# The mixer takes over the setup block: rows load tile by tile, and the first projections begin on half of the columns

## The chip, the cores and the metric

The kernel runs on one core of a Trainium2 chip. Five engines work side by side, each from its own list of instructions: PE (matrix products and transposes), DVE (VectorE, element by element), ACT (ScalarE, functions), POOL (GpSimd) and SP (SyncE, which here only issues loads). They wait for each other through semaphores. The metric is the device time of one execution in microseconds (us); a measurement is a median of several.

## The reference

One layer of a hybrid encoder works on 2048 rows of 1024 numbers, with 16 learned "meta" rows ahead of them.

```
h = rmsnorm(concat(meta, x), norm_mix)
a_lin, a_gate, pb, cb, cc, cx, g_a, g_b, g_c = split(h @ w_in)
u   = layernorm(causal_dwconv31(a_lin * sigmoid(a_gate)) + conv_b)
y_a = silu(u) @ w_conv_out
y_b = pool_mixer(pb)                          # trailing means over 2, 4, 8, 16 rows
y_c = (cb * causal_dwconv3(cc * cx)) @ w_sc_out
x   = x + (sigmoid(g_a)*y_a + sigmoid(g_b)*y_b + sigmoid(g_c)*y_c) @ w_out
x   = x + hier_moe(rmsnorm(x))                # 32 experts, 2 for each row
out = rmsnorm(x)[16:]
```

All of it is in float32. Each product of two matrices is made as three products of rounded parts: a number is split into a high part and the small rest, its low part.

## The kernel before, in words

The program has blocks, one after the other, each begun and ended by a barrier over all engines: `setup`, `mixer`, the output projection with the router, the experts, and the last sum and norm. The change touches `setup` and the beginning of `mixer`.

`setup` loads small parameters, turns them by transposes on PE into a form with one channel for each partition (`conv_taps`, `chan`), and normalizes and turns the 16 meta rows. It also issues, from SP, loads whose results only the mixer needs: the gains `g_mix`, the first 512 rows of `x` as one load, the first four weight units, and the two parts of `wo_raw`.

`mixer` goes over the 2048 rows in four chunks (`ch`) of 512. A chunk begins with its rows normalized. On ACT, `square_row` sums the squares of each of the four tiles of 128 rows and `rows_sqrt` takes the root; on DVE, `norm_rows` scales the four tiles; on PE, `turn` transposes a tile by eight transposes; ACT's `turned_high` writes the high half (`h_hi`), DVE's `turned_low` the low half (`h_lo`), each in two pieces for a tile. Columns of `h_hi` and `h_lo` are rows of the input; in the first chunk 16 columns for the meta rows lie ahead of the 512, and a projection there runs in two halves of 264 columns.

Weights come as 60 units for each chunk, of 512 KB in most cases, through four buffers (`RING`). SP loads a unit (`MixWeights.load`), ACT casts its high part (`split`), POOL subtracts to get the low part (`w_lo`, semaphore `lo_made`), and PE multiplies. A unit on all 512 or 528 columns is 24 or 48 matmuls. The lists of all engines are written out in a fixed order, so an instruction waits behind everything ahead of it on its engine.

In the first chunk the first two units (`unit_a(0, 0, 0)` and `unit_a(0, 0, 1)`) give the linear part and the gate of the first 128 channels. After both, ACT takes the sigmoid of the gate and DVE begins with the 31 taps of the convolution.

## Time and profile before

| | |
|---|---|
| median of 3 runs | 2250.25 us (2247.67 to 2254.03) |
| the profiled execution's own time | 2251.29 us |
| its span, from the first to the last instruction | 2249.6 us |
| PE busy | 2016.5 us, 90% of the span |
| DVE busy | 1589.8 us, 71% |
| POOL busy | 960.7 us, 43% |
| ACT busy | 804.7 us, 36% |
| mean granted clock of PE | 0.958 |

The span is what the timeline covers; the own time also holds what lies around it. Busy shares are means over stages of different kinds, so they do not tell what a stage waits for; the rows further down are taken from single stages. In a row, the text in square brackets is the idle time of the engine ahead of the instruction and what ended it. SPq and ACTq are issues of loads on those queues; PEld is the weight load of PE, which runs beside its matmuls.

### The profile page before, as it was taken

What the parts mean: (1) busy time and instruction counts of PE and PEld (TensorE: products, weight loads), DVE (VectorE), ACT (ScalarE), POOL (GpSimd) and SP (SyncE); (2) the same over time, 40 slices, a digit from 0 to 9 for tenths busy, and PEclk for the clock granted to TensorE, in tenths of its full rate; (3) what the DMA queues carried; (4) which work ended last, traced back from release to release, by engine and by line L of the source; (5) the groups of instructions that cost most, each with busy time, mean ns of one, the idle gap of its engine ahead of it and who ended that gap; (6) DMA issues with size and microseconds to landing.
All of it is one profiled execution on the core that took longest, in us unless ns stands there. A gap on an engine that the chain in (4) does not pass through costs nothing. (4 is left out here: it accounts for less than half of the span.)

```text
span 2249.6 us, 29900 instructions
## 1 busy us (share of the span) xinstructions
PE 2016.5 (90%) x9598; PEld 1663.8 (74%) x9599; DVE 1589.8 (71%) x2179; ACT 804.7 (36%) x1111; POOL 960.7 (43%) x682
## 2 busy tenths in 40 slices
PE   4999999999999999999999986999579999999910
PEld 4998888878788877888877875888457877777700
DVE  3988755997756997667998443555557677688747
ACT  3222342223342223342222223222246565577622
POOL 2446444445454455444445422333344344433400
PEclk9999999999999999999999997999789999999965
DMA  5323334423335323334323315447157678789668
GB/s 155 122 84 94 92 103 143 119 83 93 96 93 163 96 87 93 97 94 131 90 87 93 105 53 180 150 150 260 54 167 261 229 251 275 265 285 320 247 237 355
DMA packets 363163, 346.07 MB, mean 154 GB/s; under 512 B 19156, under 2 KB 326512, under 8 KB 361024
## 3 DMA queue, kind: packets, MB, share of 16 engines
q1 hardware_dynamic: 337968, 293.00, 40.4%
q0 software_dynamic: 16128, 34.39, 4.3%
q10 hardware_dynamic: 8976, 17.47, 2.1%
q8 instruction: 58, 0.95, 0.2%
q14 instruction: 33, 0.27, 0.0%
HBM read 303.09 MB, written 62.14 MB: 162 GB/s over the span
## 5 line engine op out<-in xcount | busy, mean ns | idle before, releaser
L497 POOL TENSOR_TENSOR w_lo<-raw,w_hi 128x1024 fp32r<-128x1024 f32 (+1 forms) x240 | 643.5, 2683 | 679.6 <-ACT w_hi L394 679.6
L158 PE MATMUL ps_mix<-h_hi,w_hi 128*128 128x512 f32 (+1 forms) x1696 | 635.3, 375 | 1.4 <-DVE h_lo L520 1.4
L159 PE MATMUL ps_mix<-h_lo,w_hi 128*128 128x512 f32 (+1 forms) x1696 | 635.5, 375 | 0.0
L160 PE MATMUL ps_mix<-h_hi,w_lo 128*128 128x512 f32 (+1 forms) x1696 | 632.6, 373 | 0.0
L538 DVE SCALAR_TENSOR_TENSOR acc<-u,conv_taps,acc 128x512 f32<-128x512 f32 x480 | 536.3, 1158 | 1.3
L158 PEld LDWEIGHTS ps_mix<-h_hi,w_hi 128*128 128x128 f32 x1696 | 319.3, 188 | 65.4 <-issue 1.9
L159 PEld LDWEIGHTS ps_mix<-h_lo,w_hi 128*128 128x128 f32 x1696 | 318.9, 188 | 61.5 <-issue 1.9
L160 PEld LDWEIGHTS ps_mix<-h_hi,w_lo 128*128 128x128 f32 x1696 | 319.8, 189 | 58.8
L394 ACT CAST w_hi<-raw 128x1024 fp32r<-128x1024 f32 (+1 forms) x240 | 240.4, 1003 | 244.9 <-PE ps_mix L160 244.9
L1500 DVE TENSOR_TENSOR w_lo<-w_raw,w_hi 128x1024 fp32r<-128x1024 f32 x128 | 150.8, 1220 | 40.4 <-ACT w_hi L1447 39.5
L158 PE MATMUL ps_moe<-w_hi,xg_hi 128*128 128x512 f32 x392 | 160.2, 409 | 20.3 <-DVE xg_lo L1554 15.5
L160 PE MATMUL ps_moe<-w_hi,xg_lo 128*128 128x512 f32 x392 | 156.2, 399 | 0.0
L159 PE MATMUL ps_moe<-w_lo,xg_hi 128*128 128x512 f32 x392 | 155.9, 398 | 0.0
L1447 ACT CAST w_hi<-w_raw 128x1024 fp32r<-128x1024 f32 x128 | 124.3, 1045 | 21.2 <-PEq L864 21.2
L158 PE MATMUL ps_out<-wo_hi,m_hi 128*128 128x512 f32 x256 | 106.5, 416 | 27.3 <-POOL m_lo L974 21.7
L1399 POOL DMA_INDIRECT y<-y_sb,y_place x54 | 70.8, 1312 | 85.5 <-issue 58.0
L158 PEld LDWEIGHTS ps_moe<-w_hi,xg_hi 128*128 128x128 f32 x392 | 74.4, 190 | 42.3 <-DVE xg_lo L1554 15.8
L974 POOL TENSOR_TENSOR m_lo<-m_raw,m_hi 128x1024 fp32r<-128x1024 f32 x16 | 38.1, 2382 | 154.3 <-ACT m_hi L1023 154.3
L160 PE MATMUL ps_out<-wo_hi,m_lo 128*128 128x512 f32 x256 | 102.1, 399 | 0.0
L159 PE MATMUL ps_out<-wo_lo,m_hi 128*128 128x512 f32 x256 | 101.6, 397 | 0.0
L1380 POOL DMA_INDIRECT xg<-hf,now x50 | 61.7, 1233 | 62.8 <-PE ps_moe L1589 25.5
L160 PEld LDWEIGHTS ps_moe<-w_hi,xg_lo 128*128 128x128 f32 x392 | 74.2, 189 | 17.8
(254 smaller groups left out, 2988.6 us busy)
## 6 DMA issues: line engine op xcount, KB each, us to landing
raw<-in_w_in SPq DMA_DIRECT2D x192, 512.0 KB, 3.8
w_raw<-in_w SPq DMA_DIRECT2D x128, 512.0 KB, 5.6
wd_raw<-in_w SPq DMA_DIRECT2D x32, 1024.0 KB, 7.2
y<-y SPq DMA_DIRECT2D x16, 1024.0 KB, 8.1
rows<-in_x SPq DMA_DIRECT2D x4, 2048.0 KB, 10.4
raw<-in_w_sc_out SPq DMA_DIRECT2D x32, 256.0 KB, 2.9
raw<-in_w_conv_out SPq DMA_DIRECT2D x16, 512.0 KB, 3.4
merged<-m ACTq DMA_DIRECT2D x4, 2048.0 KB, 11.7
```

What stands on the lines that cost most here:

```text
L158: pe.matmul(out, w_hi, x_hi, start=start, stop=False)
L159: pe.matmul(out, w_hi, x_lo, start=False, stop=False)
L160: return pe.matmul(out, w_lo, x_hi, start=False, stop=stop)
L394: act.copy(w_hi[s][:, 0:ks, :], raw[s][:, 0:ks, :]).then_inc(hi_made, 1)
L497: pool.tensor_tensor(w_lo[s][:, 0:ks, :], raw[s][:, 0:ks, :], w_hi[s][:, 0:ks, :].bitcast(F32), ALU.subtract).then_inc(lo_made, 1)
L538: dve.scalar_tensor_tensor(out=acc[:, i, :], in0=src, scalar=conv_taps[:, k, i:i + 1], in1=acc[:, i, :], op0=ALU.mult, op1=ALU.add).then_i ...
L974: pool.tensor_tensor(m_lo[s % 2][:, :, :], m_raw[s % 4][:, :, :], m_hi[s % 2][:, :, :].bitcast(F32), ALU.subtract).then_inc(m_lo_done, 1)
L1380: pool.indirect_dma_start(out=xg[:, i, :], out_offset=None, in_=hf, in_offset=bass.IndirectOffsetOnAxis(ap=now[:, 0:1], axis=0), bounds_ch ...
L1399: pool.indirect_dma_start(out=y, out_offset=bass.IndirectOffsetOnAxis(ap=place[i][:, 0:1], axis=0), in_=y_sb[:, i, :], in_offset=None, bou ...
L1447: act.copy(w13_hi[p][:, k, :], w13_raw[p][:, k, :]).then_inc(w13_hi_done[p], 1)
L1500: dve.tensor_tensor(w13_lo[p][:, k, :], w13_raw[p][:, k, :], w13_hi[p][:, k, :].bitcast(F32), ALU.subtract).then_inc(w13_split[p], 1)
```

## The change

`setup` is gone, and its work stands at the beginning of the mixer's own lists. The barrier between the two goes with it. SP now issues the first 512 rows as four loads, each with its own semaphore, the first of them ahead of everything else; between them stand the meta rows, the gains and weight unit 0. The six small parameter loads are issued by ACT. The norms of the first chunk are made in two parts: tiles 0 and 1 with the meta rows, then tiles 2 and 3. PE projects the first 264 columns of units 0 and 1 (meta rows and the first 248 rows) between the transposes of the later tiles, and their other 264 columns after the last tile. ACT casts unit 0 after the first root, unit 1 after the second, and units 2 and 3 after the high halves of tile 3. The scratch tensors of the old setup lie over `m`, which is written much later. The later chunks keep their order.

```diff
+        at = place()
         m = sb("m", [P, KD, TC])
+        tap_rows, param_rows = over("tap_rows", at, [P, P]), over("param_rows", at + 512, [32, P])
+        mrow, junk = over("meta_rows", at + 1024, [N_META, D]), over("meta_squares", at + 1024 + 4 * D, [N_META, D])
...
-        def rows_bank(t, q):
-            return (0, 6)[t % 2] + q
+        def rows_bank(ch, t, q):
+            return ((0, 6) if ch else (4, 6))[t % 2] + q
 
         @block.sync
         def _(sp):
+            def first_rows(t):
+                sp.dma_start(rows[:, t, :], x_v[:, t, :]).then_inc(first_loaded[t], 16)
+
+            first_rows(0)
+            sp.dma_start(mrow[:, :], meta).then_inc(meta_loaded, 16)
+            first_rows(1)
+            sp.dma_start(g_mix[:, :], norm_mix.to_broadcast([P, D])).then_inc(gains, 16)
+            weights.load(sp, 0)
+            first_rows(2)
+            first_rows(3)
+            for n in range(1, RING):
+                weights.load(sp, n)
+            for k in range(2):
+                sp.dma_start(wo_raw[:, k, :], w_out.rearrange("a (k p) n -> p (a k) n", p=P)[:, k, :]).then_inc(wo_loaded[k], 16)
...
-            act.wait_ge(rows_loaded, 16)
-            for t in range(4):
-                square_row(0, t)
-            rows_sqrt(0)
-            for n in range(RING):
-                split(n)
-            for t in range(4):
-                turned_high(0, t)
+            def first_square(t):
+                act.wait_ge(first_loaded[t], 16)
+                if t:
+                    act.wait_ge(first_squares, t if t == 1 else t + 1)
+                act.activation(squared[:, :, :], rows[:, t, :].rearrange("p (a n) -> p a n", a=2), ACT.Square,
+                               accum_out=ms_first[:, t + 1:t + 2]).then_inc(first_squares, 1)
+
+            def first_sqrt(part, of):
+                act.wait_ge(first_step, (1, 3)[part])
+                act.activation(ms_first[:, of], ms_first[:, of], ACT.Sqrt).then_inc(first_root, 1)
+
+            act.dma_start(tap_rows[0:CONV_K * KC, :], conv_w.rearrange("a k (c p) -> (a k c) p", p=P)).then_inc(params_loaded, 16)
+            for at, src, n in ((0, conv_b, KC), (4, conv_ln_g, KC), (8, conv_ln_b, KC), (12, pool_scale, KD)):
+                act.dma_start(param_rows[at:at + n, :], src.rearrange("a (c p) -> (a c) p", p=P)).then_inc(params_loaded, 16)
+            act.dma_start(param_rows[20:32, :], sc_w.rearrange("a k (c p) -> (a k c) p", p=P)).then_inc(params_loaded, 16)
+            act.wait_ge(made, 1)
+            first_square(0)
+            act.wait_ge(meta_loaded, 16)
+            act.activation(junk[:, :], mrow[:, :], ACT.Square, accum_out=ms_first[0:N_META, 0:1]).then_inc(first_squares, 1)
+            first_square(1)
+            first_sqrt(0, slice(0, 3))
+            split(0)
+            first_square(2)
+            first_square(3)
+            turned_high(0, 0)
+            turned_high(0, 1)
+            first_sqrt(1, slice(3, 5))
+            split(1)
+            turned_high(0, 2)
+            turned_high(0, 3)
+            split(2)
+            split(3)
...
+            def first_mean(part, of):
+                dve.wait_ge(first_squares, (3, 5)[part])
+                dve.tensor_scalar(ms_first[:, of], ms_first[:, of], 1.0 / D, EPS, ALU.mult, ALU.add).then_inc(first_step, 1)
+
+            def first_rstd(part, of):
+                dve.wait_ge(first_root, part + 1)
+                dve.reciprocal(rstd_first[:, of], ms_first[:, of]).then_inc(first_step, 1)
+                dve.wait_ge(first_step, (2, 4)[part])
+
+            def first_norm(t):
+                dve.scalar_tensor_tensor(out=rows[:, t, :], in0=rows[:, t, :], scalar=rstd_first[:, t + 1:t + 2],
+                                         in1=g_mix[:, :], op0=ALU.mult, op1=ALU.mult).then_inc(rows_normed, 1)
+
+
+            dve.memset(u[:, :, 0:UC - N_META], 0.0)
+            first_mean(0, slice(0, 3))
+            first_rstd(0, slice(0, 3))
+            dve.wait_ge(gains, 16)
+            first_norm(0)
+            dve.scalar_tensor_tensor(out=mrow[:, :], in0=mrow[:, :], scalar=rstd_first[0:N_META, 0:1],
+                                     in1=g_mix[0:N_META, :], op0=ALU.mult, op1=ALU.mult).then_inc(first_normed, 1)
+            first_norm(1)
+            first_mean(1, slice(3, 5))
+            dve.wait_ge(params_turned, 1)
+            dve.tensor_copy(conv_taps[:, :, :], ps[:, 3, 0:CONV_K * KC].rearrange("p (k c) -> p k c", c=KC)).then_inc(params_read, 1)
+            dve.tensor_copy(chan[:, :], ps[:, 3, 128:160]).then_inc(params_read, 1)
+            dve.wait_ge(meta_turned, 1)
+            dve.tensor_copy(h_hi[:, :, 0:N_META], meta_cols).then_inc(meta_hi_made, 1)
+            dve.wait_ge(meta_hi_made, 1)
+            dve.tensor_tensor(h_lo[:, :, 0:N_META], meta_cols, h_hi[:, :, 0:N_META].bitcast(F32),
+                              ALU.subtract).then_inc(meta_ready, 1)
+            turned_low(0, 0)
+            turned_low(0, 1)
+            first_rstd(1, slice(3, 5))
+            first_norm(2)
+            first_norm(3)
+            turned_low(0, 2)
+            turned_low(0, 3)
+            dve.wait_ge(params_read, 2)
...
+            def half_with_context(n, bank, q):
                 hi, lo = weights_of(n)
-                for q in range(2):
-                    at = slice(q * WH, (q + 1) * WH)
-                    last = group(ps[:, bank + q, 0:WH], hi, lo, range(KD), h_hi[:, :, at], h_lo[:, :, at])
-                last.then_inc(tile_done, 1)
+                at = slice(q * WH, (q + 1) * WH)
+                return group(ps[:, bank + q, 0:WH], hi, lo, range(KD), h_hi[:, :, at], h_lo[:, :, at])
...
-            for t in range(4):
-                turn(0, t)
+            pe.wait_ge(made, 4)
+            pe.wait_ge(params_loaded, 6 * 16)
+            n = CONV_K * KC
+            pe.transpose(ps[:, 3, 0:n], tap_rows[0:n, :], ident[0:n, 0:n])
+            pe.transpose(ps[:, 3, 128:160], param_rows[:, :], ident[0:32, 0:32]).then_inc(params_turned, 1)
+            turn(0, 0)
+            pe.wait_ge(first_normed, 1)
+            for k in range(KD):
+                last = pe.transpose(ps[:, 1, k * N_META:(k + 1) * N_META], mrow[:, k * P:(k + 1) * P],
+                                    ident[0:N_META, 0:N_META])
+            last.then_inc(meta_turned, 1)
+            turn(0, 1)
+
+            pe.wait_ge(meta_ready, 1)
+            pe.wait_ge(h_ready, 4)
+            half_with_context(unit_a(0, 0, 0), 0, 0)
+            turn(0, 2)
+            half_with_context(unit_a(0, 0, 1), 2, 0)
+            turn(0, 3)
+            pe.wait_ge(h_ready, 8)
+            half_with_context(unit_a(0, 0, 0), 0, 1).then_inc(tile_done, 1)
+            pe.wait_ge(params_read, 2)
+            half_with_context(unit_a(0, 0, 1), 2, 1).then_inc(tile_done, 1)
+
             for ch in range(CH):
                 pe.wait_ge(h_ready, ch * 8 + 8)
                 for i in range(KC):
+                    if not ch and i == 0:
+                        continue
```

ACT at the beginning of the program, before (down to the first of the high halves; `w_hi` is the high part of a weight unit):

```order
L254 ACT_TABLE_LOAD
L254 ACTIVATE meta_squares,ms<-meta_rows 16x1024 [waits loaded]
L256 ACT_TABLE_LOAD
L256 ACTIVATE ms<-ms 16x1 [waits sq]
...
L399 ACTIVATE squared,ms<-rows 128x1024 [waits rows_loaded]
L399 ACTIVATE squared,ms<-rows 128x1024 [waits squares] x3
L404 ACTIVATE ms<-ms 128x4 [waits squares]
L394 CAST w_hi<-raw 128x1024 [waits raw_loaded0]
L394 CAST w_hi<-raw 128x1024 [waits raw_loaded1]
...
L409 CAST h_hi<-ps_mix 128x4x128 [waits turned] x8
```

and now:

```order
L355 ACT_TABLE_LOAD [waits first_loaded0]
L355 ACTIVATE squared,ms_first<-rows 128x1024 [waits made]
L369 ACTIVATE meta_squares,ms_first<-meta_rows 16x1024 [waits meta_loaded]
L355 ACTIVATE squared,ms_first<-rows 128x1024 [waits first_squares,first_loaded1]
L360 ACT_TABLE_LOAD
L360 ACTIVATE ms_first<-ms_first 128x3 [waits first_step]
L329 CAST w_hi<-raw 128x1024 [waits raw_loaded0]
L355 ACTIVATE squared,ms_first<-rows 128x1024 [waits first_squares,first_loaded2]
L355 ACTIVATE squared,ms_first<-rows 128x1024 [waits first_squares,first_loaded3]
L344 CAST h_hi<-ps_mix 128x4x128 [waits turned] x4
L360 ACTIVATE ms_first<-ms_first 128x2 [waits first_step]
L329 CAST w_hi<-raw 128x1024 [waits raw_loaded1]
```

The four squares now have a wait each, with the cast of the first weight unit among them; the first table load stands behind the wait for the first tile, and the casts of the other units behind high halves.

DVE at the same place, before (up to the normalization of the rows):

```order
L263 TENSOR_SCALAR ms<-ms 16x1 [waits sq]
L265 RECIPROCAL rstd<-ms 16x1 [waits root]
L268 SCALAR_TENSOR_TENSOR meta_rows<-meta_rows,rstd,g_mix 16x1024 [waits gains,root]
L272 COPY conv_taps<-ps_setup 128x124 [waits moved]
L273 COPY chan<-ps_setup 128x32
L275 CAST h_hi<-ps_setup 128x8x16
L277 TENSOR_TENSOR h_lo<-ps_setup,h_hi 128x8x16 [waits read]
...
L506 TENSOR_SCALAR ms<-ms 128x4 [waits squares]
L510 RECIPROCAL rstd<-ms 128x4 [waits rows_root]
L513 SCALAR_TENSOR_TENSOR rows<-rows,rstd,g_mix 128x1024 [waits rows_step]
L513 SCALAR_TENSOR_TENSOR rows<-rows,rstd,g_mix 128x1024 x3
```

and now:

```order
L659 TENSOR_SCALAR ms_first<-ms_first 128x3 [waits first_squares]
L663 RECIPROCAL rstd_first<-ms_first 128x3 [waits first_root]
L667 SCALAR_TENSOR_TENSOR rows<-rows,rstd_first,g_mix 128x1024 [waits gains,first_step]
L676 SCALAR_TENSOR_TENSOR meta_rows<-meta_rows,rstd_first,g_mix 16x1024
L667 SCALAR_TENSOR_TENSOR rows<-rows,rstd_first,g_mix 128x1024
L659 TENSOR_SCALAR ms_first<-ms_first 128x2 [waits first_squares]
L681 COPY conv_taps<-ps_mix 128x124 [waits params_turned]
L682 COPY chan<-ps_mix 128x32
L684 CAST h_hi<-ps_mix 128x8x16 [waits meta_turned]
L686 TENSOR_TENSOR h_lo<-ps_mix,h_hi 128x8x16 [waits meta_hi_made]
L485 TENSOR_TENSOR h_lo<-ps_mix,h_hi 128x4x128 [waits h_hi_made] x4
L663 RECIPROCAL rstd_first<-ms_first 128x2 [waits first_root]
```

The meta rows are normalized between tiles 0 and 1, and the copies of the parameters stand behind tile 1 and ahead of the low halves.

PE from its first transpose to the third weight unit, before (`w_hi0` and `w_hi1` are the first and second unit; rows left out are the other matmuls of the same unit):

```order
L285 MATMUL ps_setup<-ident,tap_rows 128x124
L286 MATMUL ps_setup<-ident,param_rows 128x32
L290 MATMUL ps_setup<-ident,meta_rows 128x16 x8
...
L732 MATMUL ps_mix<-ident,rows 128x128 x32
L158 MATMUL ps_mix<-h_hi,w_hi0 128x264
L159 MATMUL ps_mix<-h_lo,w_hi0 128x264
L160 MATMUL ps_mix<-h_hi,w_lo0 128x264
...
L158 MATMUL ps_mix<-h_hi,w_hi1 128x264
```

and now:

```order
L742 MATMUL ps_mix<-ident,tap_rows_52 128x124
L743 MATMUL ps_mix<-ident,param_rows_53 128x32
L735 MATMUL ps_mix<-ident,rows 128x128 x8
L747 MATMUL ps_mix<-ident,meta_rows_54 128x16 x8
L735 MATMUL ps_mix<-ident,rows 128x128 x8
L158 MATMUL ps_mix<-h_hi,w_hi0 128x264
L159 MATMUL ps_mix<-h_lo,w_hi0 128x264
L160 MATMUL ps_mix<-h_hi,w_lo0 128x264
...
L735 MATMUL ps_mix<-ident,rows 128x128 x8
L158 MATMUL ps_mix<-h_hi,w_hi1 128x264
...
L735 MATMUL ps_mix<-ident,rows 128x128 x8
L158 MATMUL ps_mix<-h_hi,w_hi0 128x264
```

The 32 transposes ahead of the first projection have become 16, and eight each follow 24 matmuls of unit 0 and 24 matmuls of unit 1; unit 0 comes again for its second columns.

## Rows read from the trace of the kernel before

**Rows 1.** Windows view, two stretches: busy us (and count) by engine, granted clock, DMA

```profile
54.32:1342.36 1288.04, 1279.25 (x5970) 1055.84 (x5968) 993.99 (x1028) 377.44 (x483) 628.31 (x235) 1.00 0.34 100
1601.00:1649.00 48.00, 10.08 (x42) 8.90 (x42) 24.77 (x93) 12.57 (x16) 19.40 (x25) 0.50 0.29 95
```

**Rows 2.** Timeline, setup: start us, us, engine, line, operation, [idle before <-releaser]

```profile
0.88 0.39 SPq L231 DMA_DIRECT2D tap_rows<-in_conv_w  x1
...
3.01 0.35 SPq L235 DMA_DIRECT2D meta_rows<-in_meta  x1
3.40 0.42 SPq L236 DMA_DIRECT2D g_mix<-in_norm_mix  x1
...
4.34 11.07 SPq L193 DMA_DIRECT2D raw<-in_w_in  x4
5.02 1.06 ACT L254 ACTIVATE meta_squares<-meta_rows 16x1024 f32<-16x1024 f32 x1 [2.87 <-DMA meta_rows<-in_meta]
...
6.19 1.28 ACT L256 ACT_TABLE_LOAD   x1
...
7.48 0.20 ACT L256 ACTIVATE ms<-ms 16x1 f32<-16x1 f32 x1
...
8.38 1.27 DVE L268 SCALAR_TENSOR_TENSOR meta_rows<-meta_rows,rstd,g_mix 16x1024 f32<-16x1024 f32 x1 [0.51 <-DMA g_mix<-in_norm_mix]
...
11.39 0.29 DVE L277 TENSOR_TENSOR h_lo<-ps_setup,h_hi 128x128 fp32r<-128x128 f32 x1
15.45 2.18 SPq L241 DMA_DIRECT2D wo_raw<-in_w_out  x2
18.05 1.06 ACT L399 ACTIVATE squared<-rows 128x1024 f32<-128x1024 f32 x1 [10.37 <-PEq L217]
```

**Rows 3.** Timeline, from the first square to the first projection

```profile
19.23 1.06 ACT L399 ACTIVATE squared<-rows 128x1024 f32<-128x1024 f32 x1
...
22.98 0.20 ACT L404 ACTIVATE ms<-ms 128x4 f32<-128x4 f32 x1 [0.24 <-DVE ms L506]
...
23.43 11.28 DVE L513 SCALAR_TENSOR_TENSOR rows<-rows,rstd,g_mix 128x1024 f32<-128x1024 f32 x4
24.20 12.76 POOL L497 TENSOR_TENSOR w_lo<-raw,w_hi 128x1024 fp32r<-128x1024 f32 x4 [22.60 <-ACT w_hi L394]
...
28.09 1.97 PE L732 MATMUL ps_mix<-ident,rows 128*128 128x128 f32 x8 [1.35 <-DVE rows L513]
...
34.63 2.47 DVE L520 TENSOR_TENSOR h_lo<-ps_mix,h_hi 128x512 fp32r<-128x512 f32 x4
...
36.05 3.65 PE L732 MATMUL ps_mix<-ident,rows 128*128 128x128 f32 x16 [5.99 <-DVE h_lo L520]
...
41.09 0.59 PE L158 MATMUL ps_mix<-h_hi,w_hi 128*128 128x264 f32 x1 [1.40 <-DVE h_lo L520]
```

**Rows 4.** Timeline of PE: first projections, and transposes in the second chunk

```profile
44.12 0.41 PE L159 MATMUL ps_mix<-h_lo,w_hi 128*128 128x264 f32 x1
...
44.49 0.28 PE L158 MATMUL ps_mix<-h_hi,w_hi 128*128 128x264 f32 x1
...
54.32 0.28 PE L158 MATMUL ps_mix<-h_hi,w_hi 128*128 128x264 f32 x1
...
345.08 1.03 PE L732 MATMUL ps_mix<-ident,rows 128*128 128x128 f32 x8
```

**Rows 5.** Windows view of two stretches of loading, and a lone 512 KB load

```profile
8.00:12.00 4.00, 1.03 (x8) 0.92 (x8) 2.15 (x5) 0.00 (x0) 0.00 (x0) 1.00 1.00 400
14.00:17.00 3.00, 0.00 (x0) 0.00 (x0) 0.00 (x0) 0.00 (x0) 0.00 (x0) 1.00 1.20 290
...
g_mix<-in_norm_mix SPq DMA_DIRECT2D x1, 512.0 KB, 4.9
```

**Rows 6.** Windows view, a pause of PE and the stretch 1.3 us behind it

```profile
498.49:500.44 1.95, 0.00 (x1) 0.03 (x1) 1.95 (x5) 1.21 (x2) 0.63 (x1) 1.00 0.84 242
501.77:505.18 3.41, 3.41 (x10) 2.63 (x9) 3.41 (x7) 0.00 (x0) 0.04 (x1) 0.50 0.34 101
```

145 lines of the change are left out of this document (39 added, 106 removed).

## The prediction

> **What bounds the kernel now.** I read the stretches first, then the timeline of the first 41 us engine by engine, then the DMA views of the same time. Between 54.32 and 1342.36 us, from the third weight unit of the first chunk to the end of the mixer, the matmul engine (PE) is busy for 1279.25 of 1288.04 us [rows 1]. The mixer, more than half of the kernel, is therefore paced by PE, and it lasts as long after its first matmul as PE has work. The 8.8 us of pauses look like waits for VectorE (DVE): in the one shown DVE works through all of its 1.95 us [rows 6]. DVE's work in a chunk begins with the same first units, so these pauses move with PE. What follows the mixer waits for its end. So the time from the start to the third weight unit adds to the total one for one, and the change lies wholly inside it.
>
> In that stretch the chain is this. SyncE (SP) issues all loads; a block of issues for the four weight units takes 11.07 us and the two for `wo_raw` end at about 17.6 [rows 2]. The setup block ends when every engine has reached its end, SP too, and the first square of a row starts at 18.05 although the setup's last arithmetic ended at 11.7; its releaser is a sequencer, not a load [rows 2]. After that come four squares, a root, four row normalizations of 11.28 us in all, 32 transposes, and the splits into high and low; the first projection matmul starts at 41.09 and the first two units, 96 matmuls, end where the next begins, at 54.32 [rows 3, 4].
>
> **The change, step by step.** All loads of rows now stand first, tile by tile, and no barrier follows.
>
> First tile in place: SP's first issue was at 0.88 [rows 2]. A small load (64 KB, issued 3.01) let its reader start at 5.02, so the fixed part is at most 2.0 us; 512 KB at the 400 GB/s at which the rows moved are 1.3 us [rows 2, 5]. That gives 4.2. The other bound is the one lone 512 KB load, 4.9 us from issue, which gives 5.8 [rows 5]. Nothing says which is nearer, since that load repeats one row of memory and ran behind others; I take 5.0.
>
> ScalarE (ACT): in the new order the first table load waits for the tile, which before lay under the load. So 1.28 (table), three squares (tile 0, meta, tile 1) at a pitch of 1.18, and 1.28 again for the root's table: 5.0 + 1.28 + 3.54 + 1.28 = 11.1 [rows 2, 3]. From root to first normalization is 0.45, so that one starts at 11.55 [rows 3].
>
> DVE: a normalization alone takes 1.27, with 16 partitions or 128 alike [rows 2]. Beside the subtraction of GpSimd (POOL) the last three took (11.28 - 1.27) / 3 = 3.34 each [rows 3]. The first weight unit is cast behind the root, so one subtraction of POOL falls in here: 11.55 + 1.27 + 3.34 + 1.27 = 17.4 for tile 0, meta and tile 1. Were there no such meeting, it would be 2.1 less; I keep it, because the row shows it each time.
>
> Behind that on DVE: one small step, the two parameter copies and the meta halves, four of about 0.3, together about 1.1, and four low halves in 2.47, to 21.0 [rows 2, 3]. The other chain, PE's eight transposes of tile 1 (1.97), the cast and the last low half (about 0.6 each), ends at about 20.7 and is covered by it [rows 3]. PE's first projection starts at about 21.1 instead of 41.09.
>
> PE then does: 24 matmuls on the first columns of unit 0. Of the 96 before, 15 started every 0.22 us in the first 3.3 us, until 44.3, and 81 every 0.12 in the 9.9 after that [rows 3, 4]; so 15 x 0.22 + 9 x 0.12 = 4.4, to 25.5. Eight transposes at the full clock, 1.0, to 26.5. 24 matmuls of unit 1, 2.9, to 29.4. Eight transposes, 1.0, to 30.4. A pause for the high and low halves of the last tile, 1.4 as it is now between 39.70 and 41.09, to 31.8 [rows 3]. 48 matmuls for the second columns, 5.8, to 37.6. The gain is 54.32 - 37.6 = 16.7. With the first tile at 4.2 or 5.8 it is 17.5 or 15.9.
>
> What is costed at nothing, and its cover: the six small parameter loads move to ACT's queue, issued at about 0.35 each from 0.9 [rows 2]; they end by 3.2, before the first tile. The gains and weight unit 0 lie behind two row tiles; at the rate seen for 512-byte pieces, 290 GB/s, a unit is 1.8 us [rows 5], the gains land at about 8.2 and the unit at 10.0, 1.3 us before ACT can use it; each us beyond would delay everything. Tiles 2 and 3 land at about 11.3 and 12.6, and are squared behind that cast. Unit 1 is cast after tile 1's high halves, and its subtraction ends by about 25.0, where PE needs it at 26.5. Normalizing tiles 2 and 3 beside that subtraction (3.34 + 1.27 from 21.2) ends at 25.8: the first by 24.5, just ahead of 25.5, the second covered by 3.6 us. Units 2 and 3 are cast only after tile 3's high halves, which now end at about 31.1: cast by 32.1 and 33.1, subtracted by about 35 and 38.5; PE comes to them at 37.6 and 43.4. Both sides of this start from the same transposes, so the 2.6 us of cover for unit 2 stay whenever they come.
>
> The profiled execution took 2251.29 us, 1.69 around its span and 1.04 over the median. 2251.29 - 16.7 = 2234.6.
>
> **A rule against the change, weighed at two places.** The rows show the loads of rows and weights moving at 400 and 290 GB/s, the second rate in pieces of 512 KB one behind the other [rows 5]. The Trainium skill, "DMA: Bandwidth & Descriptors", section "Bandwidth", advises batches of 1 MiB or more and gives 0.95 us for 64 KB and 6.15 us for 1 MB of pure transfer; halfway, about 3.4 us for 512 KB, is an estimate from that page. By it the first tile would land at 6.3 and the time be 2235.9; by the rows it is 2234.6. The row of the root shows its activation at 7.48, 0.01 after the table load of 1.28 ended [rows 2]. The skill, "ScalarE: Activation LUTs", section "What ACT_TABLE_LOAD costs", adds a drain of 1.38 us to each switch of tables; two switches now on the path would make 2237.4. This trace shows no such drain.
>
> **The rivals.** *The interrupted start keeps PE at the lower clock.* PE now works in pieces, and the half rate of the first 3.3 us could last until 3.3 us after the last pause. A pause of 1.95 us at 498.49 was followed by a stretch granted 0.50 of the clock, 1.2 instead of 2.4 GHz [rows 6]. Then from 21.1: 5.3 + 2.0 + 5.3 + 2.0 + 1.4, to 37.1, and 15 x 0.22 + 33 x 0.12 = 7.3, to 44.4. The gain is 9.9, the time 2241.4. Against it: from 21.1 to 30.4 PE has no wait, and before, the clock rose while such matmuls ran without a wait, at 44.3 [rows 4].
>
> *The loads in pieces are slow and the tables dear.* If the first tile lands as late as the lone 512 KB load, at 5.8, and each of the two table switches on the path costs twice its 1.28, the chain ends 0.8 + 2.6 = 3.4 later: gain 13.3, time 2238.0. The 0.01 between the table load and the root speaks against the second half [rows 2], nothing yet against the first. The two places of the Trainium skill named above would have it so.
>
> *The gain is given back.* If something in the mixer kept a time of its own, the early start would end in a longer wait: 2250. The candidate is the weight stream, where SP waits for POOL; but in the whole mixer PE pauses 8.8 us only [rows 1], so nothing there is close to its limit.
>
> *Slower.* PE could stay at half clock far into the first chunk; each us so spent costs 0.5, so the change loses once that stretch grows by more than 33 us, past about 58 us, and shows as slower by 0.3% (6.8 us; less cannot be told from no change here) past 71; a stretch to 80 would give 2262. Half clock did last from 1601 to 1649, but with PE busy 10.08 of 48 us [rows 1]; here it is nearly always busy, so this is unlikely.
>
> **How the numbers follow.** Forecast 0.73; lower clock 0.15; slow loads 0.06; given back 0.04; slower 0.02. The first three are all faster by over 0.3%: 0.94; within: 0.04; slower: 0.02. The mechanism's own bounds are 2233.8 (first tile at 4.2) and 2242.2 (at 5.8, with the lower clock). The three runs of before lie 2.6 below to 3.8 above their median; with that added at both ends the range is 2230 to 2243.
>
> **What would show it.** Right: first square by about 6.3 with a table load ahead of it, no wait for a sequencer; first normalization near 11.6, the next two about 4.6 together; first projection matmul near 21; the 97th near 37.6; the third unit's wait on POOL none; the stretch from there to the end of the mixer again 1288 us long. Wrong: a first tile after 6, a second table load followed by a gap, matmuls of 264 columns still at 0.22 us after 32, PE waiting for `lo_made` of units 1 or 2, or a mixer that is longer than 1290 us after its 97th matmul.

## The result

The changed kernel took 2228.78 us (median of 4 runs, 2227.4 to 2231.18), the kernel before 2250.34 (4 runs, 2247.67 to 2254.03): ratio 0.9902 with an interval of 0.9888 to 0.9917, faster by 21.6 us. Measured a second time (e1 below) it was 2231.67 (6 runs) against 2248.9 (17 runs): 0.9922 [0.9904, 0.994], or 17.2 us. The prediction was 2234.6 with a range from 2230; the first median lies 1.2 below the range, the second inside it.

The profiled execution of the changed kernel took 2231.18 us with a span of 2229.5, before 2251.29 and 2249.6. Those 20.1 us fall on these stages, cut at the start of the first projection matmul, at the 97th (the third weight unit) and at the end of the mixer:

| us | before | after | difference |
|---|---|---|---|
| start to first projection matmul | 41.09 | 21.35 | 19.74 |
| start to 97th matmul | 54.32 | 38.83 | 15.49 |
| 97th matmul to end of mixer | 1288.04 | 1284.67 | 3.37 |
| projection out and routing | 306.69 | 305.50 | 1.19 |
| experts | 496.49 | 494.93 | 1.56 |
| tail | 104.07 | 105.57 | -1.50 |

The last three together are 1.25. The change doesn't touch them. A second profile of the same program had them 0.5 longer, and in the kept traces they add up to between 902.4 (g3) and 907.4 us (e2) in no order that follows the edits, so I take them for scatter. Two rows of the table need an explanation: the start, which was forecast, and the 3.37 us behind it, which were not.

**The start.** The timeline of the changed kernel, ScalarE (ACT), GpSimd (POOL) and VectorE (DVE) (start us, us, engine, line, operation, and in brackets the idle time before it and its releaser; answers to [rows 2, 3]):

```profile
5.87 1.28 ACT L355 ACT_TABLE_LOAD   x1 [5.71 <-DMA rows<-in_x]
7.16 1.06 ACT L355 ACTIVATE squared<-rows 128x1024 f32<-128x1024 f32 x1
...
10.40 1.28 ACT L360 ACT_TABLE_LOAD   x1
11.70 0.20 ACT L360 ACTIVATE ms_first<-ms_first 128x3 f32<-128x3 f32 x1
12.15 1.28 DVE L667 SCALAR_TENSOR_TENSOR rows<-rows,rstd_first,g_mix 128x1024 f32<-128x1024 f32 x1
12.39 1.04 ACT L329 CAST w_hi<-raw 128x1024 fp32r<-128x1024 f32 x1 [0.49 <-DMA raw<-in_w_in]
13.35 1.27 DVE L676 SCALAR_TENSOR_TENSOR meta_rows<-meta_rows,rstd_first,g_mix 16x1024 f32<-16x1024 f32 x1
13.52 4.50 POOL L462 TENSOR_TENSOR w_lo<-raw,w_hi 128x1024 fp32r<-128x1024 f32 x1 [11.88 <-ACT w_hi L329]
14.54 1.27 DVE L667 SCALAR_TENSOR_TENSOR rows<-rows,rstd_first,g_mix 128x1024 f32<-128x1024 f32 x1
16.17 1.88 DVE L659 TENSOR_SCALAR ms_first<-ms_first 128x2 f32<-128x2 f32 x1 [0.36 <-ACT squared L355]
18.78 2.47 DVE L485 TENSOR_TENSOR h_lo<-ps_mix,h_hi 128x512 fp32r<-128x512 f32 x4
```

Nothing waits for a sequencer any more: what releases the first square, or rather the table load ahead of it, is a load of rows. The second table load is followed by its root 0.02 us after it ended (10.40 + 1.28, 11.70), with no gap. The three normalizations stand back to back from 12.15 to 15.81, and here it is POOL's subtraction that waits (4.50 long instead of about 2.4) and DVE's next small step behind it (1.88 long). That is one execution. In the second profile of the same kernel (e1) weight unit 0 was cast half a us sooner (11.90), POOL began first, and DVE's normalization of the meta rows was held:

```profile
13.03 2.43 POOL L462 TENSOR_TENSOR w_lo<-raw,w_hi 128x1024 fp32r<-128x1024 f32 x1 [11.39 <-ACT w_hi L329]
13.15 3.39 DVE L676 SCALAR_TENSOR_TENSOR meta_rows<-meta_rows,rstd_first,g_mix 16x1024 f32<-16x1024 f32 x1
```

It is so in e2, f2, g3 and g4 too (3.38 to 3.40).

Its TensorE (PE) rows in the same view (answer to [rows 3, 4]):

```profile
21.35 0.56 PE L158 MATMUL ps_mix<-h_hi,w_hi 128*128 128x264 f32 x1 [3.03 <-DVE h_lo L485]
...
25.89 0.40 PE L160 MATMUL ps_mix<-h_hi,w_lo 128*128 128x264 f32 x1
26.11 0.30 PE L158 MATMUL ps_mix<-h_hi,w_hi 128*128 128x264 f32 x1
...
26.48 1.04 PE L735 MATMUL ps_mix<-ident,rows 128*128 128x128 f32 x8
...
32.88 0.39 PE L158 MATMUL ps_mix<-h_hi,w_hi 128*128 128x264 f32 x1 [1.56 <-DVE h_lo L485]
...
38.83 0.29 PE L158 MATMUL ps_mix<-h_hi,w_hi 128*128 128x264 f32 x1
```

Single matmuls fall from 0.40 to 0.30 us at 26.1: that is where PE went to the full clock, and the pause of 1.56 us ahead of 32.88 did not take it back.

**The mixer behind it.** Windows view of the changed kernel, the stretch of [rows 1] and the places that answer to [rows 6] (busy us and count of PE, weight load, DVE, ACT, POOL; granted clock, DMA share, GB/s):

```profile
38.83:1323.50 1284.67, 1278.74 (x5970) 1054.96 (x5968) 994.22 (x1028) 377.98 (x484) 619.74 (x236) 1.00 0.34 101
483.58:484.56 0.98, 0.00 (x0) 0.03 (x1) 0.98 (x4) 0.94 (x2) 0.00 (x0) 1.00 0.76 220
484.56:488.00 3.44, 3.44 (x15) 2.87 (x16) 3.44 (x4) 0.27 (x1) 1.73 (x1) 1.00 0.35 102
```

The same 5970 matmul records, but PE's idle time is 5.93 us (1284.67 - 1278.74) where it was 8.79 [rows 1]. Its seven pauses are now 0.80, 0.98, 0.85, 0.99, 0.85, 0.61 and 0.85; before they were 0.85, 1.95, 0.91, 1.95, 0.91, 1.32 and 0.91. The pause of [rows 6] that was 1.95 us has become 0.98, and no stretch at half clock follows it. The idle time gave 2.86 of the 3.37, PE's busy time the other 0.51. POOL, with one instruction more in the stretch, was busy 8.6 us less. The page's groups, before and then after (busy us, mean ns of one | idle time ahead):

```profile
L497 POOL TENSOR_TENSOR w_lo<-raw,w_hi 128x1024 fp32r<-128x1024 f32 (+1 forms) x240 | 643.5, 2683 | 679.6 <-ACT w_hi L394 679.6
```

```profile
L462 POOL TENSOR_TENSOR w_lo<-raw,w_hi 128x1024 fp32r<-128x1024 f32 (+1 forms) x240 | 632.4, 2636 | 671.7 <-ACT w_hi L329 671.7
```

The same 240 subtractions of the same shapes are shorter by 47 ns on average. A mean holds both the subtraction's own length and the time that it is held up by DVE; the shortest ones (of the smaller shape, 128x640) come nearest to the first alone. By source line, before and then after (shortest, median and longest in ns):

```profile
L497 POOL TENSOR_TENSOR w_lo<-raw,w_hi x240: 1582/2622/5772, 24.2 to 1322.2; 128x1024 fp32r<-128x1024 f32 x104, 128x640 fp32r<-128x640 f32 x16
```

```profile
L462 POOL TENSOR_TENSOR w_lo<-raw,w_hi x240: 1569/2574/5678, 13.5 to 1303.3; 128x1024 fp32r<-128x1024 f32 x104, 128x640 fp32r<-128x640 f32 x16
```

### The profile page after: what moved, and what is told of

The parts are those of the page before. It is cut to its first block and busy times, and to the rows that moved or that the text cites. A ratio compares the mean times of both kernels' runs of the same rounds, so it can differ in the third digit from the quotient of the medians.

```text
span 2229.5 us, 29898 instructions
## 1 busy us (share of the span) xinstructions
PE 2014.4 (90%) x9598; PEld 1661.8 (75%) x9599; DVE 1585.3 (71%) x2179; ACT 804.7 (36%) x1111; POOL 944.6 (42%) x683
## 5 line engine op out<-in xcount | busy, mean ns | idle before, releaser
L462 POOL TENSOR_TENSOR w_lo<-raw,w_hi 128x1024 fp32r<-128x1024 f32 (+1 forms) x240 | 632.4, 2636 | 671.7 <-ACT w_hi L329 671.7
L158 PEld LDWEIGHTS ps_moe<-w_hi,xg_hi 128*128 128x128 f32 x392 | 74.1, 189 | 40.3 <-DVE xg_lo L1581 16.7
```

Of the source, the lines that this page charges most:

```text
L158: pe.matmul(out, w_hi, x_hi, start=start, stop=False)
L462: pool.tensor_tensor(w_lo[s][:, 0:ks, :], raw[s][:, 0:ks, :], w_hi[s][:, 0:ks, :].bitcast(F32), ALU.subtract).then_inc(lo_made, 1)
```

## The experiments

Theories, of which the runs e1 to e4 were made for the first two; the third came after them. **S**: only the start matters, the mixer behind it is the same work, and 3.4 us are scatter. **M**: the new order at the start shifts when DVE and POOL meet in every later chunk. **A**: the changed code places its two new small tensors, `ms_first` and `rstd_first` of five numbers each, ahead of `rows` (a line of the change that the diff ahead leaves out; f2's edit shows it). Rounded up, they take 64 bytes in all; so `rows`, `w_hi`, `w_lo`, `acc` and all that follow lie 64 bytes higher, while `raw`, `h_hi`, `u` and `g_mix` stay, and that alone makes the subtraction quicker and the pauses shorter.

**e1: the changed kernel again**, unedited.

> The changed kernel once more, unaltered, for a tighter interval and a second profile. Theory S (the start alone counts): what the first 97 projection matmuls gained, 15.5 us, is all that is gained; the further 5 to 6 us of the first measurement are chance of single executions, and the ratio comes out near 0.993, the stretch from the 97th matmul to the end of the mixer anywhere between 1284 and 1289. Theory M (meetings of VectorE and GpSimd): the new start also shifts the subtractions of GpSimd against VectorE's work, PE's pauses in the mixer get shorter for good; ratio 0.990 to 0.992, that stretch again 1284 to 1286 us, the first pause of each of chunks 1 to 3 about 1.0, 1.0 and 0.6.

Measured: 2231.67, 0.9922 [0.9904, 0.994]. 97th matmul at 39.34, the stretch behind it 1284.66, all seven pauses the same to 0.01 us. The shorter stretch is no scatter of one execution: S falls. The pauses are those that M gave for this run; A gives the same.

**e2: the first projections on all columns at once**, with the rest of the change kept.

```diff
-            half_with_context(unit_a(0, 0, 0), 0, 0)
             turn(0, 2)
-            half_with_context(unit_a(0, 0, 1), 2, 0)
             turn(0, 3)
-            pe.wait_ge(h_ready, 8)
-            half_with_context(unit_a(0, 0, 0), 0, 1).then_inc(tile_done, 1)
             pe.wait_ge(params_read, 2)
-            half_with_context(unit_a(0, 0, 1), 2, 1).then_inc(tile_done, 1)
...
-                    if not ch and i == 0:
-                        continue
```

> The changed kernel without the first half projections between the transposes: units 0 and 1 are projected whole after tile 3. Both theories: transposes of tile 3 end near 26.7, first projection matmul near 28.2, the 97th near 41.4 instead of 38.8, so 2.6 us slower than the changed kernel. If the interleaving were worth the 4 to 5 us that it looks like in the program order, the 97th would come after 43. Theory M adds that the stretch behind it may differ by 1 to 3 us, since the phase is another; theory S says that it is the same as that of the changed kernel within 1 us or as scattered as that of the kernel before.

Measured: 2236.42 (5 runs), 0.9942 [0.9923, 0.9961]; 4.75 over e1 on the same chip. Its timeline:

```profile
21.39 4.58 DVE L667 SCALAR_TENSOR_TENSOR rows<-rows,rstd_first,g_mix 128x1024 f32<-128x1024 f32 x2
...
29.44 0.56 PE L158 MATMUL ps_mix<-h_hi,w_hi 128*128 128x264 f32 x1 [1.45 <-issue]
...
42.85 0.29 PE L158 MATMUL ps_mix<-h_hi,w_hi 128*128 128x264 f32 x1
```

The half columns are worth 3.5 us at the 97th matmul against e1's 39.34, and 4.0 against the first profile. The 2.6 expected start from that first profile's 38.8, and in it the normalizations of tiles 2 and 3 took 3.32; here they took 4.58 beside the subtraction of unit 1, as they did in e1 (4.60). The stretch behind is 1284.73, so the halves have no part in the 3.4.

**e3: the barrier ends early, alone.** On the kernel before, SyncE's weight loads and the `wo_raw` loads move from the setup to the head of the mixer.

```diff
-            for n in range(RING):
-                weights.load(sp, n)
-            for k in range(2):
-                sp.dma_start(wo_raw[:, k, :], ...)
...
         @block.sync
         def _(sp):
+            for n in range(RING):
+                weights.load(sp, n)
+            for k in range(2):
+                sp.dma_start(wo_raw[:, k, :], ...)
             for n in range(RING, CH * UNITS):
```

> The kernel before, with the loads of the first four weight units and of wo_raw moved out of the setup block to the head of the mixer's own list, so that the setup's barrier no longer waits for their issues. Expected: first square near 13.9 (when the rows land) or a little earlier instead of 18.05, first projection matmul near 36.9, gain 4.2 us (ratio 0.998). If the barrier is not what the first square waited for, it stays near 18 and the ratio at 1.

Measured: 2243.42 (11 runs), 0.9976 [0.9965, 0.9987]. Its timeline:

```profile
13.75 1.06 ACT L399 ACTIVATE squared<-rows 128x1024 f32<-128x1024 f32 x1 [5.99 <-DMA rows<-in_x]
...
36.74 0.59 PE L158 MATMUL ps_mix<-h_hi,w_hi 128*128 128x264 f32 x1 [1.40 <-DVE h_lo L520]
...
51.27 0.28 PE L158 MATMUL ps_mix<-h_hi,w_hi 128*128 128x264 f32 x1
```

The barrier held the first square back by 4.3 us (18.05 before [rows 2]); 4.35 of that reach the first projection and 3.05 the 97th matmul, as PE here stayed below the full clock for 6.2 us from its first projection on, before for 3.3. The medians differ by 5.5, more than the path explains. The other 12.4 of the 15.5 come from rows tile by tile, the setup within, and the halves together; only the halves were taken out by themselves. Its stretch is 1286.82. The pauses, up to 2.10, add up to 9.16, no less than before (8.79); what is shorter is PE's busy time (1277.66 against 1279.25), with no stretch at half clock. An earlier start does not shorten the pauses.

**e4: the start's chain made shorter**, on the changed kernel: a root without use loads the table while the first tile is under way, the high halves of tile 0 come ahead of the square of tile 2 and those of tile 1 ahead of that of tile 3, and a small step and the parameter copies come behind the low halves.

```diff
             act.wait_ge(made, 1)
+            act.activation(ms[:, 0:1], ms_first[:, 4:5], ACT.Sqrt)
             first_square(0)
...
-            first_square(2)
-            first_square(3)
             turned_high(0, 0)
+            first_square(2)
             turned_high(0, 1)
+            first_square(3)
...
-            first_mean(1, slice(3, 5))
-            dve.wait_ge(params_turned, 1)
-            dve.tensor_copy(conv_taps[:, :, :], ...)
-            dve.tensor_copy(chan[:, :], ...)
...
             turned_low(0, 1)
+            first_mean(1, slice(3, 5))
+            dve.wait_ge(params_turned, 1)
+            dve.tensor_copy(conv_taps[:, :, :], ...)
+            dve.tensor_copy(chan[:, :], ...)
```

> The changed kernel with three things moved off the path to the first projection: a root of one element at the head of ScalarE's list, so that its table is loaded under the row load and no second load follows; the squares of tiles 2 and 3 behind the high halves of tiles 0 and 1; and VectorE's small step for tiles 2 and 3 and the two parameter copies behind the low halves of tile 1. Expected: no table load between 5.9 and the sigmoid, first projection matmul near 18.0 instead of 21.35, the 97th near 35.5, 3.3 us faster than the changed kernel by theory S. By theory M it is that plus or minus up to 3 us from another phase in the chunks.

Measured: 2228.19 (5 runs), 0.991 [0.9891, 0.993]. Its timeline:

```profile
5.90 1.06 ACT L355 ACTIVATE squared<-rows 128x1024 f32<-128x1024 f32 x1 [1.12 <-DMA rows<-in_x]
...
11.76 1.05 ACT L329 CAST w_hi<-raw 128x1024 fp32r<-128x1024 f32 x1 [2.03 <-DMA raw<-in_w_in]
...
17.59 0.56 PE L158 MATMUL ps_mix<-h_hi,w_hi 128*128 128x264 f32 x1 [1.45 <-DVE h_lo L486]
17.85 0.17 DVE L660 TENSOR_SCALAR ms_first<-ms_first 128x2 f32<-128x2 f32 x1 [0.36 <-ACT squared L355]
...
34.46 0.29 PE L158 MATMUL ps_mix<-h_hi,w_hi 128*128 128x264 f32 x1
```

The 97th matmul comes 4.4 us sooner than in the changed kernel and the median is 3.5 below e1, but the two intervals overlap. ACT now waits 2.03 for weight unit 0, with the high halves behind it: that load looks like the next limit, which no run tests. The order of the start is a different one and the stretch is 1284.89, as without it. M, by which such an order should move the meetings, finds nothing here.

**f1: the kernel before, 64 bytes higher.** A tensor that nothing uses is placed ahead of `rows`; no instruction changes.

```diff
     c["rstd"] = rstd = sb("rstd", [P, 4])
+    sb("shift", [P, 16])
     c["rows"] = first_rows = sb("rows", [P, 4, D])
```

> The kernel before with nothing changed but 64 bytes of unused space ahead of the rows, so that every tensor of the mixer from the rows on lies 64 bytes higher, as it does in the changed kernel (there two new small tensors take that space), while the raw weights, h and u stay. Theory A (addresses): GpSimd's subtraction gets as quick as in the changed kernel, 2.40 us when alone instead of 2.43, mean 2.63 instead of 2.67; the stretch from the 97th matmul to the mixer's end falls from 1288 to about 1284.7, the first pauses of chunks 1 to 3 from 2.0, 2.0, 1.3 to about 1.0, 1.0, 0.6; ratio about 0.9985. Theory M (the new order at the start shifts the meetings): all of these stay as before, ratio 1.000.

Measured: 2245.03 (11 runs, 2243.62 to 2248.2), 0.9985 [0.9976, 0.9993] of 2249.39 (17 runs). By the ratio that is 3.4 us (1.6 to 5.4), by the medians 4.4. Its windows, the whole stretch and the pause that answers to [rows 6]:

```profile
52.44:1337.42 1284.98, 1278.69 (x5970) 1054.96 (x5968) 994.07 (x1028) 377.80 (x483) 616.93 (x235) 1.00 0.34 100
497.16:498.13 0.97, 0.01 (x2) 0.03 (x1) 0.97 (x4) 0.93 (x2) 0.00 (x0) 1.00 0.90 263
```

With the old start, the stretch and the pause are those of the changed kernel. In this execution the 97th matmul also came 1.9 us sooner than before (54.32), 0.4 of it by the first projection and the rest because PE was at the full clock almost from that matmul on, instead of 3.3 us behind it. That moment differs between executions of one kernel too (4.8 us behind the first projection in the changed kernel, in e1 only after all 24 matmuls), so the price of the 64 bytes is read from the stretch, 3.06 us shorter here than in before. Its page has the subtraction at 2634, and its shortest one takes 1568 ns:

```profile
L498 POOL TENSOR_TENSOR w_lo<-raw,w_hi 128x1024 fp32r<-128x1024 f32 (+1 forms) x240 | 631.9, 2634 | 686.1 <-ACT w_hi L395 686.1
```

**f2: the changed kernel, 64 bytes lower.** The two small tensors are placed behind all the others.

```diff
-        ms_first, rstd_first = sb("ms_first", [P, 5]), sb("rstd_first", [P, 5])
         rows = sb("rows", [P, 4, D])
...
         tmp = sb("tmp", [P, 2, TC])
+        ms_first, rstd_first = sb("ms_first", [P, 5]), sb("rstd_first", [P, 5])
```

> The changed kernel with its two new small tensors put at the end of the memory, so that all others lie where they lay before. Theory A: subtraction 2.43 alone, mean 2.67, the stretch behind the 97th matmul 1287 to 1288, pauses about 2.0, 2.0, 1.3 again; 3 us slower than the changed kernel, ratio near 0.9935. Theory M: stretch 1284.7, pauses 1.0, 1.0, 0.6, ratio as the changed kernel's 0.992.

Measured: 2233.94 (6 runs, 2232.97 to 2242.97), 0.994 [0.9924, 0.9956]; by the medians 15.5 below before, by the ratio 13.5 (9.9 to 17.1). Both fit the part of the start, 14.9 here at the 97th matmul. The median is 0.7 from the forecast, in part by luck: its 97th matmul is 1.8 later than the forecast's, and the forecast started from an execution 1.0 above its median. Its windows:

```profile
39.40:1328.14 1288.74, 1279.31 (x5970) 1055.87 (x5968) 996.12 (x1028) 377.58 (x484) 624.97 (x236) 1.00 0.34 100
483.57:485.53 1.96, 0.01 (x2) 0.03 (x1) 1.96 (x5) 1.21 (x2) 0.63 (x1) 1.00 0.86 248
```

The new start with the old places has the old stretch and the old pause, with DVE busy through five instructions of it and POOL for 0.63, and again a stretch at half clock of 3.4 us, at 1136.6. The subtraction's shortest is back at 1582, its mean at 2654. The stretch is 4.1 longer than in the changed kernel. So A holds from both sides.

**f3, f4: e4 with 64 and with 1280 bytes more** ahead of `rows` (128 and 1344 in all):

```diff
+        sb("shift", [P, 16])
         rows = sb("rows", [P, 4, D])
```

(`[P, 320]` in f4.)

> The reordered start once more, with everything from the rows on another 64 bytes higher (128 in all over the kernel before). Theory A, if only the 64 bytes between the raw and the split weights count: another length of the subtraction, 2.37 to 2.45, and with it another stretch, 1283 to 1289. If what counts is whether the distance is a multiple of 128 bytes, the subtraction is back at 2.43 and the stretch at 1287 to 1288. Theory M: no difference, stretch 1284.9.

> The reordered start with everything from the rows on 1344 bytes higher than in the kernel before, so that raw and high weights lie at the same place modulo 4096. Theory A: a subtraction clearly quicker or slower than 2.40 if the low bits of the address decide, and the stretch with it; at equal low bits within 0.02 of one of the two lengths seen. Theory M: stretch 1284.9, subtraction 2.40.

Measured: 2227.22 (0.9905 [0.9892, 0.9918]) and 2226.03 (2225.38 to 2227.91, 0.9899 [0.9887, 0.9912]), 5 runs each; stretches 1285.51 and 1284.95. Three distances, 64, 128 and 1344, give the shorter stretch, and only the place of before gives the longer. On the same chip both lie below f2, with intervals that don't touch its own; some 4 us of that are e4's shorter start (97th matmul at 35.03 in both, 39.40 in f2). The lowest median of all kernels is f4's; from f3 it cannot be told.

**g1: 64 bytes behind the low weights only**, on the kernel before, so that `rows`, `w_hi` and `w_lo` stay and `acc` and the later tensors move.

```diff
         w_lo = [sb(f"w_lo{i}", [P, KD, P], F32R) for i in range(RING)]
+        sb("shift", [P, 16])
```

> The kernel before with 64 unused bytes behind the low weights instead of ahead of the rows: rows, high and low weights stay where they were, the accumulators and all later tensors of the mixer lie 64 bytes higher. If the distance between raw and split weights is what makes the subtraction quicker, nothing changes: alone 2.42 to 2.44, stretch 1287 to 1289, pauses 2.0, 2.0, 1.3. If it is the later tensors (VectorE's operands), the stretch falls to about 1285.

Measured: 2251.05 (one run). Its windows:

```profile
53.81:1343.54 1289.73, 1280.91 (x5970) 1057.10 (x5968) 995.11 (x1028) 377.30 (x483) 625.83 (x235) 1.00 0.34 100
498.39:500.36 1.97, 0.00 (x1) 0.03 (x1) 1.97 (x5) 1.21 (x2) 0.65 (x1) 1.00 0.84 251
```

The long pause stays, and the subtraction's mean is 2672, its shortest 1583. What counts is the place of `rows` or of the split weights, not that of `acc` and what lies behind it.

**g2: the early table load alone**, on the changed kernel.

```diff
             act.wait_ge(made, 1)
+            act.activation(ms[:, 0:1], ms_first[:, 4:5], ACT.Sqrt)
             first_square(0)
```

> The changed kernel with only the root of one element at the head of ScalarE's list, so that both table loads leave the path, and the order of everything else kept. If the two loads cost their 2.56 us on the path: first projection matmul near 18.8 instead of 21.3. If the arrival of weight unit 0 (12.4) and of tiles 2 and 3 (13.6 and 15.0) holds ScalarE's list, as the order has the squares of those tiles ahead of the first high halves: near 20.5 and under 1 us gained.

Measured: 2229.43 (4 runs), 0.9914 [0.9898, 0.9931]. Its timeline:

```profile
5.79 1.06 ACT L355 ACTIVATE squared<-rows 128x1024 f32<-128x1024 f32 x1 [1.09 <-DMA rows<-in_x]
...
11.29 1.05 ACT L329 CAST w_hi<-raw 128x1024 fp32r<-128x1024 f32 x1 [1.83 <-DMA raw<-in_w_in]
...
18.92 0.56 PE L158 MATMUL ps_mix<-h_hi,w_hi 128*128 128x264 f32 x1 [3.05 <-DVE h_lo L486]
...
36.60 0.29 PE L158 MATMUL ps_mix<-h_hi,w_hi 128*128 128x264 f32 x1
```

The first projection comes 2.4 us sooner (21.35 to 18.92), near the 2 x 1.28 of the two loads: both lay on the path. In the total 2 us can't be told apart from none here.

**g3, g4: more work for DVE** ahead of the short convolution of each chunk but the first, on the changed kernel; a small and a large copy into `tmp` before it is written anew.

```diff
+                for _ in range(1 if ch else 0):
+                    dve.tensor_copy(tmp[:, 1, 0:256], g_mix[:, 0:256])
                 for i in range(KC):
```

(in g4 all 1024 columns of `g_mix` into all of `tmp`.)

> The changed kernel with one copy of 128x256 (about 0.25 us) more on VectorE in each of chunks 1 to 3, ahead of the short convolution, into space that is free there; results are the same. If PE's pauses are just VectorE's lateness, the first pauses of the chunks grow by 0.25: about 1.2, 1.2, 0.9. If it is decided by which operation a subtraction meets, they jump by 0.7 to 1.0 or by nothing.

> The same with a copy of 128x1024 (about 0.6 us alone). Lateness: first pauses about 1.6, 1.6, 1.2. Meetings: steps that do not follow the size, among them pauses of about 2.

Measured: 2227.7 and 2235.09 (one run each). In g3 the copy takes 0.28 us, and its windows have the pause as it was:

```profile
483.73:484.72 0.99, 0.00 (x1) 0.03 (x1) 0.99 (x4) 0.95 (x2) 0.00 (x0) 1.00 0.85 238
```

In g4 the copies take 0.68, and these are the windows of the pause and of a stretch at half clock:

```profile
483.72:485.60 1.88, 0.00 (x1) 0.03 (x1) 1.88 (x5) 1.21 (x2) 0.55 (x1) 1.00 0.88 255
811.50:814.90 3.40, 3.40 (x10) 2.62 (x9) 3.40 (x6) 0.00 (x0) 0.22 (x1) 0.50 0.33 96
```

The 0.28 us cost PE at most 0.04 in a pause; the 0.68 cost 0.9 in two pauses and 1.3 in a third (from 0.61 to 1.87), more than they are long, and the stretch goes to 1289.26. The pause moves in a step. The subtraction stays quick in g4 (shortest 1569), so a slower subtraction is not needed for the long pause.

**Where the step comes from.** The timeline of DVE and POOL 20 us ahead of that pause, in the kernel before:

```profile
476.85 3.59 DVE L538 SCALAR_TENSOR_TENSOR acc<-u,conv_taps,acc 128x512 f32<-128x512 f32 x2
477.46 2.43 POOL L497 TENSOR_TENSOR w_lo<-raw,w_hi 128x1024 fp32r<-128x1024 f32 x1 [2.36 <-ACT w_hi L394]
480.36 0.68 DVE L572 TENSOR_TENSOR v<-cc,ps_mix 128x512 f32<-128x512 f32 x1
...
481.62 0.48 DVE L576 TENSOR_SCALAR tmp<-v,chan 128x512 f32<-128x512 f32 x1
```

and at the same place in the changed kernel:

```profile
462.39 0.74 DVE L503 SCALAR_TENSOR_TENSOR acc<-u,conv_taps,acc 128x512 f32<-128x512 f32 x1
462.56 2.83 POOL L462 TENSOR_TENSOR w_lo<-raw,w_hi 128x1024 fp32r<-128x1024 f32 x1 [2.56 <-ACT w_hi L329]
463.06 0.67 DVE L537 TENSOR_TENSOR v<-cc,ps_mix 128x512 f32<-128x512 f32 x1
463.65 2.29 DVE L503 SCALAR_TENSOR_TENSOR acc<-u,conv_taps,acc 128x512 f32<-128x512 f32 x1
465.87 0.47 DVE L541 TENSOR_SCALAR tmp<-v,chan 128x512 f32<-128x512 f32 x1
```

Before, the subtraction meets a step of `acc`, whose tensors all lie in SBUF (the memory beside the engines; PSUM is the one that PE writes its products to), and holds it until it ends: 3.59 for two where one takes 0.74 or less; `v` follows behind. After, `v`, which reads PSUM and one tensor of SBUF, is next, runs beside the subtraction in its usual 0.67, and the step of `acc` is held for 2.29 only. DVE's step `tmp<-v` behind this starts 16.87 us ahead of PE's pause before and 17.71 after; these 0.84 make up most of the 0.97 by which the pause is shorter. Which of the two is met is a matter of some tenths of a us: a little earlier, DVE's step `sc_lo` (at 475.58 and 460.47) starts 22.91 us ahead of the pause before and 23.11 after. The Trainium skill, "SBUF — State Buffer", section "SBUF: two separate sides", describes a port pair which either VectorE or GpSimd holds for a whole instruction while the other is blocked, and its section "Who interferes with whom" exempts an instruction of VectorE with at most one input in SBUF, outside the modes that use two ports. These rows agree on both: 0.67 for `v`, 2.29 and more for `acc`. The small step at the start, held for 1.88, has one input in SBUF too; no row shows in which mode it ran.

**What is settled and what is open.** Settled: the 64 bytes give the shorter stretch (f1, f2), through `rows` or the split weights (g1, one execution), and the start is worth 14.9 to 15.5 without them (the 97th matmul in three profiles; f2's total). Shown too: the subtraction itself is quicker with the 64 bytes. Its shortest (128x640) takes 1582 to 1587 ns in the four kernels with the place of before (before, e3, f2, g1) and 1566 to 1569 in the ten others. Argued only: that these ns tip the meeting; the probes show that such steps exist, not that this is what takes them. Open: why the place of before is the slow one, and which distance between which tensors counts.

## Why the prediction was wrong, step by step

**The step that failed** is a conclusion in the first part: "the change lies wholly inside it", the time to the third weight unit. What it was drawn from, "these pauses move with PE", held: with the start 15 us earlier and the old places (f2) the stretch is 1288.74. But the sum had no term for the 1288 us behind. They became 1284.67, because the diff's line that creates `ms_first` and `rstd_first` also moves everything placed after it by 64 bytes. The line was in the diff; I costed its instructions and not its place. No row of before gives the price; that it might be other than nothing could have widened the range below. With these 3.4 us taken off, the same sum gives 2231.2.

**The range** does not follow from its own sum: 2.6 below 2233.8 is 2231.2 and 3.8 above 2242.2 is 2246.0, not 2230 and 2243. By the sum as it should have been, the first median lies 2.4 below and the second still inside.

**The gain at the 97th matmul** was forecast as 16.7 and measured as 15.49, in e1 as 14.98. Term by term:

| | forecast | measured | e1 |
|---|---|---|---|
| first tile in place | 5.0 (4.2 to 5.8) | 5.87 | 5.67 |
| first normalization | 11.55 | 12.15 | 11.95 |
| three normalizations end | 17.4 | 15.81 | 17.74 |
| small step behind them ends | 17.7 | 18.05 | 17.81 |
| first projection matmul | 21.1 | 21.35 | 21.20 |
| first 24 matmuls | 4.4 | 5.13 | 5.42 |
| pause for the last tile | 1.4 | 1.56 | 1.56 |
| second columns, 48 matmuls | 5.8 | 5.95 | 5.94 |
| 97th matmul | 37.6 | 38.83 | 39.34 |

- *First tile.* It was in place 5.0 us after its issue at 0.88 (4.8 in e1), near the 4.9 of the lone 512 KB load [rows 5]. The upper bound was the right one, and the reason given for doubting that load (it repeats one row, behind others) did not hold. That the first matmul is only 0.25 late with a tile 0.87 late is in part luck: the squares took 3.24 instead of 3.54, and the steps behind them another 0.3 less than forecast.
- *Normalizations.* The meeting with POOL was priced rightly at about 2 us. In the first profile it fell on another instruction than forecast: DVE's three ran back to back, POOL's subtraction was the one held (4.50), and the small step behind paid 1.88. In e1 it came as forecast, on DVE's second normalization (3.39). Behind the small step the two executions differ by 0.2, and from the forecast by 0.4 and 0.1.
- *First matmuls.* PE ran below the full clock for 4.8 us instead of the 3.3 of before, which made 24 matmuls 0.7 longer; in e1 all 24 ran below it and the eight transposes behind them took 1.40. The row of before was one execution, and this length is not a constant of the start. The remainder was as forecast.
- *Covers.* Weight unit 0, forecast for 10.0, was in place only at 12.4 (11.9 in e1): not 1.3 us early but 0.49 late, 0.20 in e1; tiles 2 and 3 made ACT wait 0.24 and 0.16. The parameters on ACT's queue landed only at 9.53 and stayed covered. PE waited for no low half of units 1 to 3.

**The whole.** 2234.6 was made against the profiled execution, and the profiled execution of the changed kernel is 3.4 below it: 1.2 more at the start than forecast, then 3.4 less in the mixer and 1.25 less behind it. The median of that first measurement lies another 2.4 lower, of which 1.0 is that the profiled execution of before lay that much above its own median; that of the second lies 0.5 above.

**The rivals.** *Lower clock*: did not come; the clock rose at 26.1 (e1 during the transposes after 26.6) and stayed. *Slow loads, dear tables*: the first half was true (0.87 late, 0.67 in e1), the second was not. Of the rules of the Trainium skill that spoke for it, the one on batches in "DMA: Bandwidth & Descriptors", section "Bandwidth", had the first tile at 6.3 by the estimate made from it; it came at 5.87, in e1 at 5.67, between that and the 5.0 of the sum. The drain that "ScalarE: Activation LUTs", section "What ACT_TABLE_LOAD costs", adds to each switch shows in no row here (10.40 + 1.28, 11.70), and g2 got back the two loads themselves, 2.4 us, and no more. *Given back* and *slower*: the stretch behind got shorter, not longer.

## What to carry to other kernels

A line of a diff that creates a tensor also moves those that are placed after it; undo the move alone (an unused tensor, or the new ones placed last) before a difference in a stretch that the change doesn't touch is put down to its instructions. Where two engines take turns at a resource, waits go in steps, and 0.68 us more of work can cost 0.9 or 1.3 us where 0.28 cost next to nothing. For a start, price the first load by the lone load of its size in the trace, and have the table of the first function loaded while that load is under way.

## What the runs showed of the hardware that I had not expected

- 64 bytes in the place of the split weights, `rows` and what follows: the shortest 128x640 subtraction on GpSimd at 1566 to 1569 ns against 1582 to 1587, and a stretch of the mixer that was 3.06 us (f1) and 4.07 us (f2) apart; f1's ratio is 0.9985 [0.9976, 0.9993].
- 0.28 us more work on VectorE per chunk changed none of PE's pauses by more than 0.04, 0.68 us more lengthened two of them by 0.9 and a third by 1.3.
- Stretches of 3.4 us at 0.50 of the clock followed a pause of 1.88 us or more in before, f2, g1 and g4, one in each; in e3, with two pauses of 2.10, none came. No kernel whose pauses were all under 1.1 had one in the mixer.
- A step of 128x2 elements on VectorE took 1.88 us behind a subtraction of GpSimd, and 0.17 where e4 moved it away.
- In two executions of the same kernel one meeting fell on different engines: a subtraction of 4.50 us on GpSimd in one, a normalization of 3.39 on VectorE in the other; alone they take 2.4 and 1.27.
